# A hybrid decoder trunk on eight cores: the order of the first loads, turns and splits

### What is the reference?

```python
def rms_norm(x, g):
    xf = x.astype(jnp.float32)
    y = xf * lax.rsqrt(jnp.mean(xf * xf, axis=-1, keepdims=True) + EPS)
    return (y * g.astype(jnp.float32)).astype(x.dtype)
...
h = rms_norm(x, norm_mix[i])
proj = (h @ w_in[i]).astype(f32)
qa, ka, va, qb, fb, ib, gb, qc, kc, vc = jnp.split(proj, split_at, axis=-1)
... # three token mixers, w_out, a conv-gated MLP, a gated residual, a last norm
```

### What was edited?

It touches the order of instructions on four engines. The load queue asks for the first half of the first unit between the third and the fourth row block. TensorE turns the norm vectors behind the second row block and no longer ahead of the first. ScalarE squares three row blocks, splits the first half of the first unit, keeps the gain columns and then makes the first three slices of h; the fourth block is squared behind the sixth slice. VectorE makes the low part of the first half ahead of the first slice's low part, and the third unit's low part ahead of its wait for the row factors. No instruction is added or left out.

```diff
-            for t in range(TT):
+            for t in range(TT - 1):
                 sp.dma_start(x_rows[:, t, :], a["window"][t * P:(t + 1) * P, :]).then_inc(x_in[t], 16)
             for half, done in ((0, first_in), (1, raw_full[raw_slot(0)])):
+                if half:
+                    sp.dma_start(x_rows[:, TT - 1, :], a["window"][(TT - 1) * P:, :]).then_inc(x_in[TT - 1], 16)
                 ((matrix, _, _, c0, cols),) = UNITS[0][2]
...
             pe.wait_ge(ident_in, 16)
-            pe.wait_ge(vec_in, 16 * 3)
-            pe.transpose(banks[0][:, 0:3 * KT], vec_rows[:, :], ident[0:3 * KT, 0:3 * KT]).then_inc(small_turned, 1)
             for t in range(TT):
+                if t == TT - 2:
+                    pe.wait_ge(vec_in, 16 * 3)
+                    pe.transpose(banks[0][:, 0:3 * KT], vec_rows[:, :], ident[0:3 * KT, 0:3 * KT]).then_inc(small_turned, 1)
                 pe.wait_ge(x_in[t], 16)
...
-            for t in range(TT):
+            def square_rows(t):
+
                 act.wait_ge(x_in[t], 16)
                 if t:
                     act.wait_ge(rows_squared, t)
                 act.activation(squares[:, :], x_rows[:, t, :], ACT.Square, accum_out=stat[:, 0, t:t + 1]).then_inc(rows_squared, 1)
-                if t == 0:
-                    act.wait_ge(small_turned, 1)
-                    act.activation(gain_cols[:, :], banks[0][:, 0:3 * KT], ACT.Copy).then_inc(small_kept, 1)
-                    act.wait_ge(small_kept, 1)
-            start_h(0)
+
+            for t in range(TT - 1):
+                square_rows(t)
             split_first(0)
-            start_h(1)
-            start_h(2)
+            act.wait_ge(small_turned, 1)
+            act.activation(gain_cols[:, :], banks[0][:, 0:3 * KT], ACT.Copy).then_inc(small_kept, 1)
+            act.wait_ge(small_kept, 1)
+            for k in range(3):
+                start_h(k)
             split_first(1)
             for k in range(3, X_BANKS):
                 start_h(k)
+            square_rows(TT - 1)
             split_hi(1)
...
+            split_lo(dve, 0, slice(0, UNIT // 2), lo_dve)
             rest_of_h(0)
-            split_lo(dve, 0, slice(0, UNIT // 2), lo_dve)
             for k in range(1, X_BANKS):
                 rest_of_h(k)
...
             for k in range(X_BANKS, KT):
                 rest_of_h(k)
+            lo_here(2)
             dve.wait_ge(r_spread, 1)
...
-                lo_here(u + 2)
+                if u:
+                    lo_here(u + 2)
```

### What does the profiler show before the change?

The page is one execution under the profiler, slowest core; times in us unless marked ns, Lnnn a source line. Parts: engine busy times, 40 slices in busy tenths (PEclk is TensorE's granted clock), DMA queues, the critical chain, the costliest instruction groups (busy, mean ns, idle before and its releaser), DMA issues.

```text
span 325.5 us, 4524 instructions; the slowest of 8 cores (321.4 to 325.5 us)
## 1 busy us (share of the span) xinstructions
PE 287.8 (88%) x1731; PEld 218.7 (67%) x1731; DVE 201.2 (62%) x328; ACT 177.9 (55%) x285; POOL 84.8 (26%) x66
## 2 busy tenths in 40 slices
PE   0679799999979999798898988799999999999880
PEld 0568688998879976477677988355465658555540
DVE  0097553956693125655624038998898899883585
ACT  2583625161770143457445157977979798661451
POOL 0053000899992008000910000103053321200000
PEclk9979899999999999789999999999999999999997
DMA  6998462719155057917503496989999999999301
GB/s 181 304 268 256 131 182 78 219 47 257 31 161 197 2 118 215 303 45 186 162 2 129 131 352 209 345 231 315 335 299 323 313 315 280 339 287 339 146 2 32
DMA packets 46979, 65.63 MB, mean 202 GB/s; under 512 B 1873, under 2 KB 26841, under 8 KB 46957
## 3 DMA queue, kind: packets, MB, share of 16 engines
q1 hardware_dynamic: 45679, 63.33, 62.8%
q10 hardware_dynamic: 1278, 2.01, 3.1%
HBM read 65.04 MB, written 0.29 MB: 201 GB/s over the span
## 4 chain that ended last, share of the span: by engine, by line
PE 71%; DVE 12%; ACT 6%; issue 6%; DMA 3%; ACTq 0%; DVEq 0%
PE bank L764 45%; DVE w_lo L545 4%; PE bank L836 4%; PE bank L876 3%; PE bank L883 3%; ACT w_hi L1044 3%; DMA vec_rows<-in_norm_ple 3%; PE bank L884 3%; PE bank L990 2%; PE bank L660 2%; PE bank L718 2%; PE bank L700 1%; PE bank L925 1%; PE bank L699 1%; DVE stat L1340 1%
## 5 line engine op out<-in xcount | busy, mean ns | idle before, releaser
L764 PE MATMUL bank<-w_hi,h_parts 128*128 128x256 f32 (+2 forms) x368 | 65.6, 280 | 1.0 <-DVE keys L1377 1.0
L764 PE MATMUL bank<-h_parts,w_hi 128*128 128x512 f32 x160 | 55.3, 429 | 4.1 <-DVE w_lo L545 2.4
L545 DVE TENSOR_TENSOR w_lo<-raw_ring,w_hi 128x2048 fp32r<-128x2048 f32 (+1 forms) x18 | 41.5, 2304 | 27.3 <-ACT w_hi L1044 27.2
L764 PEld LDWEIGHTS bank<-w_hi,h_parts 128*128 128x128 f32 (+1 forms) x368 | 51.9, 173 | 3.5 <-issue 3.0
L764 PE MATMUL bank<-w_lo,h_parts 128*128 128x256 f32 (+2 forms) x184 | 49.8, 274 | 0.0
L764 PEld LDWEIGHTS bank<-h_parts,w_hi 128*128 128x128 f32 x160 | 30.9, 204 | 12.1 <-issue 3.8
L1044 ACT ACTIVATE w_hi<-raw_ring 128x2048 fp32r<-128x2048 f32 x18 | 34.4, 1911 | 0.0
L764 PE MATMUL bank<-h_parts,w_lo 128*128 128x512 f32 x80 | 33.1, 414 | 0.0
L1744 POOL TENSOR_TENSOR conv_y<-conv_y 128x128 f32<-128x128 f32 x11 | 18.5, 1683 | 55.4 <-DVE conv_y L1395 55.4
L764 PEld LDWEIGHTS bank<-w_lo,h_parts 128*128 128x128 f32 (+1 forms) x184 | 31.7, 172 | 0.0
L1738 POOL TENSOR_TENSOR bias<-bias,b_keys 66x512 f32<-66x512 f32 x12 | 18.0, 1532 | 46.7 <-DMA bias<-bias_table 24.9
(11 more groups left out here) (234 smaller groups left out, 587.2 us busy)
## 6 DMA issues: line engine op xcount, KB each, us to landing
raw_ring<-in_w_in SPq DMA_DIRECT2D x10, 1024.0 KB, 6.1
raw_more<-in_w_up SPq DMA_DIRECT2D x8, 1024.0 KB, 8.0
raw_late<-in_w_up SPq DMA_DIRECT2D x6, 1024.0 KB, 7.0
raw_ring<-in_w_up SPq DMA_DIRECT2D x6, 1024.0 KB, 10.1
raw_more<-in_w_down SPq DMA_DIRECT2D x4, 1024.0 KB, 14.9
raw_ring<-in_w_in SPq DMA_DIRECT2D x6, 512.0 KB, 6.7
raw_ring<-in_w_out SPq DMA_DIRECT2D x3, 1024.0 KB, 7.1
raw_ring<-in_w_down SPq DMA_DIRECT2D x3, 1024.0 KB, 16.2
```

The costliest lines, as they stand in the source:

```text
L545: eng.tensor_tensor(lo_of(u)[:, cols], raw_of(u)[:, cols], hi_of(u)[:, cols].bitcast(F32), ALU.subtract).then_inc(done, 1)
L764: mm = pe.matmul(dst, *((x, w) if weights_move else (w, x)), start=first and n == 0, stop=last and n == 2)
```

### What were the times without the change?

| what | value |
|---|---|
| time, median of 3 runs | 327.07 us (326.23 to 327.25) |
| profiled execution, its own time | 327.32 us |
| span of its slowest core, core 5 | 325.5 us (others 321.4 to 325.2) |
| busy share: TensorE, VectorE, ScalarE, GpSimd | 88%, 62%, 55%, 26% |
| mean granted TensorE clock of the cores | 0.969 to 0.989 of full speed |
| norm vectors landed; first transpose | 10.60; 10.74 us |
| four row block loads, from issue (0.7 to 2.1 us) to landing, least, median, most | 5.7, 8.5, 10.3 us |
| first product of the first unit | 18.07 us |
| high part of one slice of h (ScalarE); low part (VectorE) | 0.69; 0.75 us |
| DMA from 10.7 to 15.1 us | 300 GB/s |
| granted clock, 18.07 to 20 us and 20 to 21.5 us | 0.54 and 0.50 |

### Faster or slower?

Faster: a run takes 1.2% less time than it did.

The changed kernel takes 323.81 us (median of 7 executions, lowest 322.61) against 327.25 us for the kernel before, run beside it. The ratio is 0.9877, with a 95% interval of 0.9846 to 0.9908, so the change saves about 4.0 us (3.0 to 5.0).

The account below looks back on a forecast made before the run. Until 38 us each core was taken as bound by a chain over several engines, afterwards mostly by TensorE. Gains of 2.2 + 1.7 + 1.6 = 5.5 us at most, less 1.2, gave 322.8 us, range 320.6 to 325.6.

Parts of the forecast that it names:

- TensorE's gap before the third unit: TensorE's 1.69 us wait before the third unit goes, as VectorE makes the low part while idle: 1.7 us gained.
- The low clock behind the gap: After TensorE's wait before the third unit the clock is 0.59 for 4 us; this 1.6 us loss should go too.
- The earlier start: At the kernel's start, the first product comes at about 15.9 us instead of 18.07: 2.2 us gained.
- the forecast's own terms: First product: fourth block lands near 14.1 us, then a transpose (0.2), high part (0.69) and low part (0.75).
- The deduction of 1.2 us for a second gap: GpSimd's low parts hold VectorE's root steps, later h slices follow, TensorE arrives earlier: a second gap left, 1.2 us off.
- later stages would move along: Stages after the start hang on freed buffers, so they should move along with the gain; no separate size given.

### Why the prediction came out in direction and range, and where its terms missed

The forecast was 322.8 us, in a range of 320.6 to 325.6; measured were 323.81 us.

**The main cause.** The third unit's low part (2.28 us) stood on VectorE between the row factors and the scaling that ScalarE's sigmoids and then TensorE's third unit wait for. Moved into VectorE's idle time ahead of the factors, it left that path. With this move alone the kernel was 3.0 us faster (ratio 0.9909, 0.9870 to 0.9947), with all the rest of the change and this move undone only 0.8 us (0.9976, 0.9949 to 1.0003), and with both 4.0 us (0.9877).

**TensorE's gap before the third unit, forecast at 1.7 us: right.** The stage with the wait went from 8.01 to 6.08 us on all eight cores. That is 1.93 us, 0.24 us more than the printed wait of 1.69 us, about the spacing of one product.

**The low clock behind the gap, forecast at 1.6 us: right in mechanism and in size per core, but read from one core.** After the gap TensorE's granted clock had been 0.59 over 4 us on the slowest core, partly at the 1.2 GHz level. It had fallen so on five of eight cores, for 1.57 us each (12.8 against 11.23 us), a mean of 1.0 us. With the gap filled by seven products that nobody reads, and the wait for the sigmoids kept, the slow stretch was gone on all eight. The Trainium skill says in "TensorE: Matmul & The Clock Gate", under "What's actually happening", that the throttled state is the default and that activity releases it. The traces agree: products stood 0.23 us apart where TensorE had been kept busy and 0.43 us where it had not.

**The earlier start, forecast at 2.2 us: the step that failed.** The forecast counted the time of the first product and took it for the time of all that follow. It also read the start on the one core where it was latest. On that core the fourth block landed nearly as estimated (14.25 us for 14.1), but its first transpose took 0.49 us in place of 0.2 behind the idle stretch, and the forecast's own terms add up to 15.7 and not to its 15.9; the first product came at 16.49 us. In the mean of the cores it came 1.27 us earlier than before. Then 0.56 us were given back, since the first twelve products took 5.01 us in place of 4.45: TensorE had turned the row blocks in three or four pieces with waits for the transfers between them, where before it ran 24 transposes in one go, and more of the products stood 0.43 us apart. The size of this loss is loose, as one and the same start differs by execution: the twelve took 4.45, 4.39 and 3.77 us in three kernels with the old start, and 5.01 and 4.83 us in two with the new one. Net, the start was worth 0.7 us by the traces; alone, with the low part left in its old place, it gave 0.8 us by the time, not clear of noise. With ten transposes that nobody reads in the wait for the fourth block and three behind that block, the twelve took 2.84 us on all cores, while the instructions of the other engines were the same, so the slow rate came with TensorE's pauses.

**The deduction of 1.2 us for a second gap: not needed here.** GpSimd's low parts did hold VectorE's root, but one step of it on every core (2.27 us on core 0), where before it was two on seven cores. The root now begins 1.8 to 1.9 us ahead of GpSimd's next operation, where on those seven cores it was 1.0 to 1.2, and so is nearly done by then; on core 4 of the kernel before, where it began 1.8 us ahead, one step was held as well. No wait was left ahead of the third unit, with little to spare: on core 5 the last sigmoid ended at 34.30 us and the unit's products began at 34.65. On core 0 the step, 0.16 us where nothing holds it, started at 21.89 us and ended at 24.16, when the first of GpSimd's two operations of 2.4 us (from 21.75) had just ended. The Trainium skill's page "SBUF — State Buffer", section "SBUF: two separate sides", calls the ports shared by VectorE and GpSimd a lock held for a whole instruction. These times agree with it. The second gap did come up, at 0.75 us, in the kernel with the thirteen added transposes, where the row factors were spread 2.4 us earlier.

That the total came out is in part luck. The start was put 1.5 us too high and the clock 0.6 us, the gap 0.2 us too low, and 1.2 us too much were taken off. So the forecast's 4.3 us stand beside 3.6 us in the mean of the cores of the two traces, and beside 4.0 us (3.0 to 5.0) by the times. The forecast that later stages would move along held: the 3.66 us of lead at 49 us were 3.64 us at the end.

### What carries over to other kernels?

Look for an operation that stands, in an engine's order, between the arrival of a value and its use by others: moved ahead of the wait it costs nothing, if its own inputs are there by then and it ends before the value comes. Leave room for GpSimd: beside its work the moved low part took up to 3.17 us in the changed kernel, for 2.28 us alone. Price a TensorE gap by the gap and by the slower products behind it, and read that on every core, not on the slowest alone. An earlier first product is worth only what is left after the first dozen; count to the point where the products run at full rate.

### What did the runs show of the hardware that was not expected?

- A wait of 1.7 us, with TensorE busy on both sides of it, was followed by the low clock on five of eight cores in the kernel before and on six of eight with the start changed alone; the same code on the other cores kept the full clock. The wait of 0.5 us that came up with the thirteen added transposes was not followed by it on any core.
- In the changed kernel the granted clock reads 1.00 from 16.5 to 20 us on core 5, although the products of 128x512 stand 0.43 us apart there, as they do from 20 to 21.5 us in the kernel before, where it reads 0.50. So it is on six of the eight cores. At this kernel's start the spacing of the products tells the rate, and the column does not.
- VectorE's low part of 128x2048 took 3.26 us in place of 2.28 when it began 1.1 us before the end of GpSimd's operation, and 2.50 us when it began 0.34 us before that end: nearly the whole overlap was added to it.
